# Expert weights split by columns: gate and up projections as two separate products

## The chip, the cores and the metric

The kernel runs on one core of one Trainium2 chip. The core has five engines that run side by side and meet at semaphores: PE (TensorE, matmul), ACT (ScalarE), DVE (VectorE), POOL (GpSimd) and SP (SyncE, which here only issues transfers). Sixteen DMA engines move data between HBM and SBUF. The metric is device time of one execution in microseconds; the median of several executions counts. All arithmetic is float32.

## The reference

Two transformer layers over 1024 image tokens and 256 context tokens, width 1024. Each layer has adaptive norms, a mixer (retention and neighbourhood attention in layer 0, windowed attention in layer 1), and then a mixture of experts, which is the part touched here:

```
grouped_expert_mlp(h, expert, weight, w_gu, w_down):
    # 32 experts, each token goes to 2 of them
    # w_gu:   (32, 1024, 2*512)  columns 0..511 gate, 512..1023 up
    # w_down: (32, 512, 1024)
    gu  = h[rows of expert e] @ w_gu[e]
    y   = (silu(gu[:, :512]) * gu[:, 512:]) @ w_down[e]
    # each row of y is weighted and added to its token
```

An expert has 4 MB of `w_gu` and 2 MB of `w_down`; all 32 are read in each layer.

## The kernel before

The core works through one stage after another, with a meeting of all engines between most of them. The two MoE stages (layer 0 and layer 1) are the longest. Each works on blocks of 128 gathered rows, 25 blocks in layer 0 and 24 in layer 1. `moe_blocks` makes the list by rank of the experts in order of their load. A block is either whole (128 rows of one expert), a pair (64 rows of one, 64 of another), or, in layer 0 only, a main block (96 rows of one expert and 32 of a shared one that stays for three blocks). In layer 1 the order after two whole blocks and a pair is: two whole blocks, one pair, seven times over. Each such round of three blocks needs four experts. In layer 0 the blocks 2 to 8 are pair, whole, pair, whole, pair, whole, whole, and then come rounds of three main blocks and two whole ones (blocks 9 to 11 are the first main ones).

An expert's weights come in three pieces of 2 MB each, called `g`, `u` and `d`, one SP transfer each (`weight_load`, L1747 to L1752). SBUF has six buffers for pieces. The class `Moe` plans which piece goes into which buffer; SP waits (L357) until PE has done the last product that reads the old piece, and then issues the next load. The loads all stand in one queue, in the order of their first use. A piece `d` is one whole matrix, and a partition gets 16 KB of it that lie together in HBM. Of `w_gu`, partition p holds the rows 8p to 8p+7, each of 1024 columns (4 KB). The piece `g` has the rows k = 0 to 3 of each partition, gate and up columns both, and `u` the rows k = 4 to 7. So each is again 16 KB that lie together.

For block b, PE does (in `moe_pe`): `gate(b)` (half of the contraction, both projections, from piece `g`), `turn_gu(b-1)` (transposes of the gated rows, L1769), `turn(b+1)` (transposes of the gathered rows, L1764), `up(b)` (the other half, from piece `u`), `down(b-1)` (from piece `d`). All products are issued at L1759. The gate result builds up in PSUM bank 2, the up result in bank 3, over both halves. ACT then does the silu of bank 2 (L1881), DVE multiplies it with bank 3 (L1951), and `gate(b+1)` may not start before this (semaphore `mul`). DVE copies transposed rows out of PSUM (L1944, L1957) and scales the down product (L1974); POOL gathers rows (L2024) and scatters results (L2031), 512 KB each.

Two other stages load weights in a form in which a partition gets eight pieces of 2 KB that lie apart in HBM: L456 (`ada_w`, `[:, :, c:c + 512]` of `(p k) n`, k = 8) and L845 (`ab_w_in`, `swa_w_in`). Each such transfer is also 2 MB.

Of the kernel before, what the change touches and what calls it, by code (L numbers as in the profile page):

```python
# [24 lines left out]
P = 128  # L25
D = 1024
KC = D // P
# [14 lines left out]
FF = 512  # L42
# [97 lines left out]
def program(nc, A, out):  # L140
    with ExitStack() as ctx:
# [16 lines left out]
        PS = ctx.enter_context(nc.psum_tensor("PS", [P, 8, 512], F32))  # L158

        def R(a, n):  # L160
            return ar[:, a:a + n]
# [98 lines left out]
        piece_at = [SLOT1, SLOT1 + 4096, SLOT1 + 8192, SLOT0, SLOT0 + 4096, SLOT0 + 8192]  # L260
# [24 lines left out]
        def S(name):  # L285

            if name in shared:
                return S(shared[name][0])
            if name not in names:
                names[name] = sem(name)  # L290
            return names[name]

        def done(name, count):


            at = name
            while at in shared:
                at, more = shared[at]
                count = count + more
            return S(name), count  # L300
# [15 lines left out]
        class Moe:  # L316
# [42 lines left out]

            def weights(self, pe, part, b):  # L360

                for i, lo, hi in self.at[part, b]:
                    pe.wait_ge(*done(f"{self.n}_w{self.pieces[i]['buf']}", 16 * self.pieces[i]["fill"]))
                return [(self.buf(i).rearrange("p (k n) -> p k n", k=4), lo, hi) for i, lo, hi in self.at[part, b]]

        n_blk = [len(moe_blocks(l)) for l in range(2)]
        share(("{}_tr", "{}_hbT", "{}_ga", "{}_gu", "{}_silu", "{}_mul", "{}_gt", "{}_guT", "{}_dn", "{}_y"), "m0", "m1", n_blk[0])
# [462 lines left out]
        for before, after in ((pa, pb), (pb, pc)):  # L830
            a, b = before.name, after.name
# [915 lines left out]
        def weight_load(sp, l, part, e, buf):  # L1747
            if part == "d":
                return sp.dma_start(buf, A["expert_w_down"][l, bass.ds(e, 1)].rearrange("e (p k) n -> p (e k n)", k=4))
            k = 0 if part == "g" else 4  # L1750
            return sp.dma_start(buf.rearrange("p (k n) -> p k n", k=4),
                                A["expert_w_gu"][l, bass.ds(e, 1)].rearrange("e (p k) n -> p (e k) n", k=KC)[:, k:k + 4, :])  # L1752

        def block_product(out, lhsT, ws, k, cols, start, stop):

            for w, lo, hi in ws:
                wide = 32 if hi - lo == 96 else hi - lo
                for at, to in ((c, c + wide) for c in range(lo, hi, wide)):
                    mm = nc.tensor.matmul(out[at:to], lhsT[:, at:to], w[:, k, cols], start=start, stop=stop)  # L1759
            return mm  # L1760
# [8 lines left out]
                tr = nc.tensor.transpose(PS[:, 4, k * P:k * P + P], gub[s].rearrange("p (m k) -> p k m", k=4)[:, k, :], ident)  # L1769
            return tr  # L1770

        def half_product(s, half, ws):

            for k in range(4):
                for up in range(2):
                    mm = block_product(PS[:, 2 + up, :], hbT[s][:, 4 * half + k, :], ws, k, slice(up * FF, up * FF + FF),
                                       half == 0 and k == 0, half == 1 and k == 3)
            return mm

        def down_product(s, ws):  # L1780
# [20 lines left out]
        def moe_pe(pe, l):  # L1801
# [9 lines left out]
            def gate(b):  # L1811
                pe.wait_ge(*done(f"{n}_hbT", b + 1))
                if b >= 1:
                    pe.wait_ge(*done(f"{n}_mul", b))
                half_product(b % 2, 0, moe.weights(pe, "g", b)).then_inc(S(f"{n}_ga"), 1)

            def up(b):
                half_product(b % 2, 1, moe.weights(pe, "u", b)).then_inc(S(f"{n}_gu"), 1)

            def turn_gu(b):  # L1820
                pe.wait_ge(*done(f"{n}_mul", b + 1))
# [39 lines left out]
            def block(b):  # L1861
                pe.wait_ge(*done(f"{o}_hb", 16 * b + 16))
                rows_turned(0).then_inc(S(f"{o}_pe"), 1)
                pe.wait_ge(*done(f"{o}_dve", 3 * b + 3))
                pe.wait_ge(*done(f"{o}_w", 48 * b + 48))
                half_product(0, 0, [(R(piece_at[0], 4096).rearrange("p (k n) -> p k n", k=4), 0, P)])
                half_product(0, 1, [(R(piece_at[1], 4096).rearrange("p (k n) -> p k n", k=4), 0, P)]).then_inc(S(f"{o}_pe"), 1)
                pe.wait_ge(*done(f"{o}_dve", 3 * b + 4))
                gated_turned(0).then_inc(S(f"{o}_pe"), 1)
                pe.wait_ge(*done(f"{o}_dve", 3 * b + 5))  # L1870
                down_product(0, [(R(piece_at[2], 4096).rearrange("p (k n) -> p k n", k=4), 0, P)]).then_inc(S(f"{o}_pe"), 1)
            overflow(pe, l, block, first)

        def moe_act(act, l):
            n, nb = f"m{l}", n_blk[l]

            def silu(b):
                act.wait_ge(*done(f"{n}_gu", b + 1))
                if b >= 2:
                    act.wait_ge(*done(f"{n}_mul", b - 1))  # L1880
                nc.scalar.activation(sg[b % 2], PS[:, 2, :], ACT.Silu).then_inc(S(f"{n}_silu"), 1)  # L1881
            for b in range(nb):
                silu(b)

            o = f"v{l}"

            def block(b):
                act.wait_ge(*done(f"{o}_pe", 4 * b + 3))
                nc.scalar.activation(sg[0], PS[:, 2, :], ACT.Silu).then_inc(S(f"{o}_act"), 1)
            overflow(act, l, block)  # L1890

            nc.scalar.activation(ssq[:, 15:16], cst[:, C_ONE:C_ONE + 1], ACT.Sqrt)
# [511 lines left out]
```

## Time and profile before

| | us |
|---|---|
| median of 3 runs | 2780.65 (2780.28 to 2780.67) |
| the profiled execution, its own time | 2780.28 |
| its span in the profile | 2778.5 |
| PE busy | 2639.6 (95%) |
| PE busy at L1759, the expert products | 1029.7 (4608 matmul records) |
| DVE busy | 1061.7 (38%) |
| ACT busy | 552.2 (20%) |
| POOL busy | 244.6 (9%) |
| DMA | 109770 packets, 598.78 MB |
| `w_gu` loads | 128 of 2048 KB, median 12.5 us from issue to landing |
| `w_down` loads | 64 of 2048 KB, median 11.1 us |

Times in the rows are microseconds from the start of the span; the span is 1.8 us shorter than the execution's own time. In the page's table of 40 slices each slice is 69.5 us. The MoE stage of layer 0 lies from about 985 to 1551 us and that of layer 1 from about 2185 to 2723 us.

### The profile page before, as it was taken

What the parts mean: (1) busy time and instruction counts of PE and PEld (TensorE: products, weight loads), DVE (VectorE), ACT (ScalarE), POOL (GpSimd) and SP (SyncE); (2) the same over time, 40 slices, a digit from 0 to 9 for tenths busy, and PEclk for the clock granted to TensorE, in tenths of its full rate; (3) what the DMA queues carried; (4) which work ended last, traced back from release to release, by engine and by line L of the source; (5) the groups of instructions that cost most, each with busy time, mean ns of one, the idle gap of its engine ahead of it and who ended that gap; (6) DMA issues with size and microseconds to landing.
All of it is one profiled execution on the core that took longest, in us unless ns stands there. A gap on an engine that the chain in (4) does not pass through costs nothing.

```text
span 2778.5 us, 34241 instructions
## 1 busy us (share of the span) xinstructions
PE 2639.6 (95%) x13586; PEld 1336.8 (48%) x13586; DVE 1061.7 (38%) x2449; ACT 552.2 (20%) x1145; POOL 244.6 (9%) x348
## 2 busy tenths in 40 slices
PE   6999999999989999999999799899999999999991
PEld 3444456556745544433333354477755444444440
DVE  3322327206736642222222362377746511111115
ACT  2201111116821100000000130288821000000002
POOL 0010200003001110000000000000011000000002
PEclk8999999999999999999999999999999999999996
DMA  9573110206050279999998520300030799999994
GB/s 366 214 268 99 36 38 23 76 0 119 2 229 31 82 305 427 427 395 406 410 393 349 208 75 12 66 3 2 2 139 31 274 401 421 426 423 423 422 400 197
DMA packets 109770, 598.78 MB, mean 216 GB/s; under 512 B 17480, under 2 KB 20768, under 8 KB 84648
## 3 DMA queue, kind: packets, MB, share of 16 engines
q1 hardware_dynamic: 95496, 545.15, 50.4%
q0 software_dynamic: 14112, 51.39, 4.6%
q8 instruction: 111, 1.82, 0.3%
q14 instruction: 51, 0.42, 0.0%
HBM read 554.45 MB, written 42.31 MB: 215 GB/s over the span
## 4 chain that ended last, share of the span: by engine, by line
PE 90%; DVE 3%; DMA 3%; issue 1%; SPq 1%; POOLq 0%; ACT 0%; POOL 0%; DVEq 0%; ACTq 0%
PE PS L1759 36%; PE PS L887 23%; PE PS L1422 8%; PE PS L1237 4%; PE PS L1249 4%; PE PS L1260 4%; PE PS L1764 2%; PE PS L577 1%; PE PS L1397 1%; PE PS L1769 1%; PE PS L1441 1%; DVE ar L2141 1%; DMA h2d<-ar 1%; PE PS L773 1%; DMA ar<-in_expert_w_gu_dram 1%
## 5 line engine op out<-in xcount | busy, mean ns | idle before, releaser
L1759 PE MATMUL PS<-ar 128*32 128x512 f32 (+2 forms) x4608 | 1029.7, 594 | 9.6 <-DMA ar<-in_expert_w_gu_dram 3.0
L1759 PEld LDWEIGHTS PS<-ar 128*32 128x32 f32 (+2 forms) x4608 | 379.1, 138 | 622.3 <-issue 613.9
L887 PE MATMUL PS<-ar 128*128 128x512 f32 (+1 forms) x1600 | 674.1, 577 | 0.8 <-ACT ar L689 0.8
L887 PEld LDWEIGHTS PS<-ar 128*128 128x128 f32 x1600 | 298.8, 190 | 331.5 <-issue 325.7
L1422 PE MATMUL PS<-ar 128*128 128x512 f32 x576 | 255.7, 598 | 0.6 <-DVEq L416 0.6
L1881 ACT ACTIVATE ar<-PS 128x512 f32<-128x512 f32 x49 | 29.3, 597 | 1066.7 <-PE PS L1759 1066.7
L1291 DVE CUSTOM_DVE_ANT_0 ar<-PS,ar 128x640 f32<-128x640 f32 (+2 forms) x208 | 158.0, 797 | 204.3 <-POOL ar L1207 133.5
L1422 PEld LDWEIGHTS PS<-ar 128*128 128x128 f32 x576 | 107.5, 191 | 123.6 <-issue 122.8
L1346 ACT ACTIVATE ar<-ar 128x641 f32<-128x641 f32 (+4 forms) x208 | 159.7, 773 | 0.8 <-DVE ar L1291 0.8
L1974 DVE TENSOR_TENSOR ar<-PS,ar 128x1024 f32<-128x1024 f32 x49 | 60.0, 1225 | 250.3 <-PE PS L1759 145.2
L1951 DVE TENSOR_TENSOR ar<-PS,ar 128x512 f32<-128x512 f32 x49 | 33.9, 692 | 313.4 <-ACT ar L1881 313.4
L1335 ACT ACTIVATE ar<-PS 128x512 f32<-128x512 f32 (+1 forms) x208 | 133.6, 655 | 73.1 <-PE PS L1249 68.7
L1237 PE MATMUL PS<-ar 64*128 64x256 f32 (+1 forms) x800 | 133.9, 453 | 11.9 <-DVE ar L1291 10.7
L1957 DVE COPY ar<-PS 128x512 f32<-128x512 f32 x49 | 33.9, 692 | 287.5 <-PE PS L1769 287.5
L1249 PE MATMUL PS<-cst,ar 128*128 128x128 f32 x944 | 128.6, 281 | 0.9 <-DVE ar L1301 0.6
L1260 PE MATMUL PS<-ar 128*64 128x128 f32 x1888 | 126.0, 279 | 0.0
L1249 PEld LDWEIGHTS PS<-cst,ar 128*128 128x128 f32 x944 | 102.6, 142 | 42.2 <-issue 33.9
L2031 POOL DMA_INDIRECT yd<-ar x49 | 48.0, 980 | 729.6 <-DVE ar L1974 729.6
L1260 PEld LDWEIGHTS PS<-ar 128*64 128x64 f32 x1888 | 101.3, 137 | 17.2 <-issue 16.8
L1301 DVE TENSOR_SCALAR ar<-ar 128x640 f32<-128x640 f32 (+2 forms) x208 | 104.5, 544 | 3.7
L984 DVE TENSOR_TENSOR ar<-PS,ar 128x512 f32<-128x512 f32 (+1 forms) x40 | 25.5, 637 | 185.1 <-PE PS L887 185.1
L1237 PEld LDWEIGHTS PS<-ar 64*128 64x128 f32 x800 | 70.4, 191 | 47.0 <-DVE ar L1291 15.1
(233 smaller groups left out, 1857.9 us busy)
## 6 DMA issues: line engine op xcount, KB each, us to landing
ar<-in_expert_w_gu_dram SPq DMA_DIRECT2D x128, 2048.0 KB, 12.5
ar<-in_expert_w_down_dram SPq DMA_DIRECT2D x64, 2048.0 KB, 11.1
ar<-in_ada_w_dram SPq DMA_DIRECT2D x24, 2048.0 KB, 13.5
ar<-yd SPq DMA_DIRECT2D x36, 512.0 KB, 7.1
ar<-in_ab_w_in_dram SPq DMA_DIRECT2D x7, 2048.0 KB, 9.5
h2d<-ar SPq DMA_DIRECT2D x18, 512.0 KB, 2.6
ar<-in_swa_w_in_dram SPq DMA_DIRECT2D x3, 2048.0 KB, 10.1
ar<-mod SPq DMA_DIRECT2D x3, 1536.0 KB, 7.8
```

What stands on the lines that cost most here:

```text
L887: mm = nc.tensor.matmul(out_, lhs, rhs, start=(k == 0), stop=(k == KC - 1))
L1237: mm = nc.tensor.matmul(score_cols(a, half, at, keys.shape[1]), u["q"][rows_], keys[rows_], start=True, stop=True)
L1249: tr = nc.tensor.transpose(turned_cols(to, P), xat[layer][2 * (i % 3) + a][:, c * P:c * P + P], ident)
L1260: mm = nc.tensor.matmul(slot_of(i)[64 * a:64 * a + 64], half["vs"][c], ptb[layer][i % 2][:, turned_at(a, half["n"]) + c * P:][:, 0:P], sta ...
L1291: nc.vector.tensor_tensor_reduce(out=xat[layer][b][:, 0:w], in0=score_cols(a, half, half["segs"][0][1], w), in1=half["bias"], scale=-SCALE ...
L1301: nc.vector.tensor_scalar(x, x, sums[:, b + a:b + a + 1], None, ALU.mult).then_inc(S(f"{n}_n"), 1)
L1335: nc.scalar.activation(ptb[layer][i % 2][:, at:at + w], turned_cols(at, w), ACT.Copy).then_inc(S(f"{n}_pt"), 1)
L1346: nc.scalar.activation(x, x, ACT.Exp, bias=amx[:, b:b + 1], scale=-1.0, accum_out=sums[:, b:b + 1]).then_inc(S(f"{n}_e"), 1)
L1422: mm = nc.tensor.matmul(PS[:, 2 + half, :], mixed(i, k), WO[l][:, k, half * 512:half * 512 + 512], start=(k == 0), stop=(k == KC - 1))
L1759: mm = nc.tensor.matmul(out[at:to], lhsT[:, at:to], w[:, k, cols], start=start, stop=stop)
L1764: tr = nc.tensor.transpose(PS[:, k // 4, (k % 4) * P:(k % 4 + 1) * P], hb[s].rearrange("p (m k) -> p k m", k=KC)[:, k, :], ident)
L1974: V.tensor_tensor(yb[b % 2], down_out, row, ALU.mult).then_inc(S(f"{n}_y"), 1)
```

## The change

The two pieces of `w_gu` are cut by columns and not by rows of the contraction. Piece `g` now has the gate columns of all eight k, piece `u` the up columns of all eight. Each is still 2 MB in the same buffer, issued at the same place in SP's queue. A partition's 16 KB now come as eight runs of 2 KB that lie 4 KB apart in HBM. `gate(b)` is now the whole gate product and `up(b)` the whole up product. The silu waits for `gate(b)` alone; `gate(b)` waits for the silu of the block before, and `up(b)` for its multiplication.

```diff
             def weights(self, pe, part, b):
+                k = 4 if part == "d" else KC
...
-                return [(self.buf(i).rearrange("p (k n) -> p k n", k=4), lo, hi) for i, lo, hi in self.at[part, b]]
+                return [(self.buf(i).rearrange("p (k n) -> p k n", k=k), lo, hi) for i, lo, hi in self.at[part, b]]
...
-            k = 0 if part == "g" else 4
-            return sp.dma_start(buf.rearrange("p (k n) -> p k n", k=4),
-                                A["expert_w_gu"][l, bass.ds(e, 1)].rearrange("e (p k) n -> p (e k) n", k=KC)[:, k:k + 4, :])
+            c = 0 if part == "g" else FF
+            return sp.dma_start(buf.rearrange("p (k n) -> p k n", k=KC),
+                                A["expert_w_gu"][l, bass.ds(e, 1)].rearrange("e (p k) n -> p (e k) n", k=KC)[:, :, c:c + FF])
...
-        def half_product(s, half, ws):
-
-            for k in range(4):
-                for up in range(2):
-                    mm = block_product(PS[:, 2 + up, :], hbT[s][:, 4 * half + k, :], ws, k, slice(up * FF, up * FF + FF),
-                                       half == 0 and k == 0, half == 1 and k == 3)
+        def gate_product(s, up, ws):
+            for k in range(KC):
+                mm = block_product(PS[:, 2 + up, :], hbT[s][:, k, :], ws, k, slice(0, FF), k == 0, k == KC - 1)
             return mm
...
             def gate(b):
                 pe.wait_ge(*done(f"{n}_hbT", b + 1))
                 if b >= 1:
+                    pe.wait_ge(*done(f"{n}_silu", b))
+                gate_product(b % 2, 0, moe.weights(pe, "g", b)).then_inc(S(f"{n}_ga"), 1)
+
+            def up(b):
+                if b >= 1:
                     pe.wait_ge(*done(f"{n}_mul", b))
-                half_product(b % 2, 0, moe.weights(pe, "g", b)).then_inc(S(f"{n}_ga"), 1)
-
-            def up(b):
-                half_product(b % 2, 1, moe.weights(pe, "u", b)).then_inc(S(f"{n}_gu"), 1)
+                gate_product(b % 2, 1, moe.weights(pe, "u", b)).then_inc(S(f"{n}_gu"), 1)
...
             def silu(b):
-                act.wait_ge(*done(f"{n}_gu", b + 1))
+                act.wait_ge(*done(f"{n}_ga", b + 1))
```

The overflow path (`block` in `moe_pe`) is changed in the same way; no product of it stands among the 4608 records of L1759, since the blocks of the two lists already make up that number.

On PE, these are the products of blocks 1 and 2 of layer 0, before. `m0_w` with a number is a weight buffer, `m0_hbT`, `m0_guT` and `m0_y` are DVE's copies and results, `m0_hb0` a gather.

```order
L1759 MATMUL PS<-ar 128x512 [waits m0_w2,m0_mul,m0_hbT]
L1759 MATMUL PS<-ar 128x512 x7
L1769 MATMUL PS<-cst,ar 128x128 [waits m0_mul]
L1769 MATMUL PS<-cst,ar 128x128 x3
L1764 MATMUL PS<-cst,ar 128x128 [waits m0_hbT,m0_hb0]
L1764 MATMUL PS<-cst,ar 128x128 x7
L1759 MATMUL PS<-ar 128x512 [waits m0_w3]
L1759 MATMUL PS<-ar 128x512 x7
L1759 MATMUL PS<-ar 128x512 [waits m0_w4,m0_guT]
```

Each group of products waits for its buffer, and `gate(1)` for the multiplication too. The same place on PE in the changed kernel, where L1760 is the line of the products, L1770 and L1765 those of the transposes:

```order
L1760 MATMUL PS<-ar 128x512 [waits m0_w2,m0_silu,m0_hbT]
L1760 MATMUL PS<-ar 128x512 x7
L1770 MATMUL PS<-cst,ar 128x128 [waits m0_mul]
L1770 MATMUL PS<-cst,ar 128x128 x3
L1765 MATMUL PS<-cst,ar 128x128 [waits m0_hbT,m0_hb0]
L1765 MATMUL PS<-cst,ar 128x128 x7
L1760 MATMUL PS<-ar 128x512 [waits m0_w3,m0_mul]
L1760 MATMUL PS<-ar 128x512 x7
L1760 MATMUL PS<-ar 128x512 [waits m0_w4,m0_guT]
```

The number and order of the products is the same. The first product of `gate(1)` waits for the silu in place of the multiplication, and the first of `up(1)` has the wait for the multiplication added.

On ACT, the silu of layer 0 before:

```order
L1744 ACTIVATE ar<-ar 128x10
L1881 ACT_TABLE_LOAD
L1881 ACTIVATE ar<-PS 128x512 [waits m0_gu] x2
L1881 ACTIVATE ar<-PS 128x512 [waits m0_mul,m0_gu] x23
L1791 TENSOR_LOAD ar [waits r0_ctl]
```

And in the changed kernel:

```order
L1745 ACTIVATE ar<-ar 128x10
L1881 ACT_TABLE_LOAD
L1881 ACTIVATE ar<-PS 128x512 [waits m0_ga] x2
L1881 ACTIVATE ar<-PS 128x512 [waits m0_mul,m0_ga] x23
L1789 TENSOR_LOAD ar [waits r0_ctl]
```

Each silu waits for the end of `gate` and no longer for the end of `up`.

## Rows read from the trace of the kernel before

**Rows 1.** The page's 40 slices, tenths: PE busy, granted clock, DMA share.

```profile
PE   6999999999989999999999799899999999999991
PEclk8999999999999999999999999999999999999996
DMA  9573110206050279999998520300030799999994
```

**Rows 2.** The page's chain that ended last, by engine and line.

```profile
PE 90%; DVE 3%; DMA 3%; issue 1%; SPq 1%; POOLq 0%; ACT 0%; POOL 0%; DVEq 0%; ACTq 0%
PE PS L1759 36%; PE PS L887 23%; PE PS L1422 8%; PE PS L1237 4%; PE PS L1249 4%; PE PS L1260 4%; PE PS L1764 2%; PE PS L577 1%; PE PS L1397 1%; PE PS L1769 1%; PE PS L1441 1%; DVE ar L2141 1%; DMA h2d<-ar 1%; PE PS L773 1%; DMA ar<-in_expert_w_gu_dram 1%
```

**Rows 3.** Chain in order of time, layer 1: start us, us, what.

```profile
2200.28 1.46 issue
...
2297.92 0.68 PE PS L1769 x4
...
2364.88 0.68 PE PS L1769 x4
...
2366.46 3.58 PE PS L1759 x15
```

**Rows 4.** Chain in order of time, layer 0.

```profile
1001.11 1.46 issue
...
1107.95 17.76 DMA ar<-in_expert_w_gu_dram
...
1125.85 21.02 PE PS L1759 x64
...
1192.86 7.63 PE PS L1759 x65
```

**Rows 5.** MoE stretches: window and its us, busy us of each engine, clock, DMA share, GB/s.

```profile
1125.00:1200.00 75.00, 74.15 (x325) 31.27 (x326) 15.08 (x15) 1.86 (x4) 5.83 (x6) 1.00 1.01 428
2297.92:2364.88 66.96, 66.96 (x230) 28.91 (x229) 11.50 (x12) 1.79 (x3) 5.83 (x6) 1.00 1.00 420
1298.00:1410.00 112.00, 112.00 (x880) 40.49 (x876) 25.13 (x25) 2.99 (x5) 9.72 (x10) 1.00 0.97 390
```

**Rows 6.** The same view, stretches in which L456 and L845 load with 2 KB runs.

```profile
4.00:14.00 10.00, 0.00 (x0) 0.00 (x0) 0.00 (x0) 0.88 (x1) 0.00 (x0) 1.00 1.03 374
32.00:46.00 14.00, 10.07 (x171) 8.40 (x161) 8.04 (x21) 2.00 (x5) 0.00 (x0) 0.74 1.05 388
84.00:98.00 14.00, 14.00 (x84) 7.26 (x86) 3.52 (x11) 6.07 (x16) 0.00 (x0) 1.00 1.05 390
198.00:208.00 10.00, 10.00 (x41) 5.00 (x40) 2.12 (x5) 1.19 (x2) 2.40 (x2) 1.00 1.02 364
46.00:50.00 4.00, 4.00 (x16) 3.09 (x15) 1.52 (x5) 2.58 (x7) 0.00 (x0) 0.52 1.04 399
```

**Rows 7.** Loads of L1751 issued in 1042:1109, 1109:1171, 1169:1171 and 2343:2344.5.

```profile
L1751 SPq DMA_DIRECT2D ar<-in_expert_w_gu_dram x10: 337/337/338, 1042.3 to 1108.0; - x10
...
L1751 SPq DMA_DIRECT2D ar<-in_expert_w_gu_dram x8: 337/338/347, 1116.4 to 1170.0; - x8
...
DMA to landing us min/median/max: 21.0/21.0/21.0
...
L1751 SPq DMA_DIRECT2D ar<-in_expert_w_gu_dram x1: 337/337/337, 2343.7 to 2343.7; - x1
...
DMA to landing us min/median/max: 14.8/14.8/14.8
```

**Rows 8.** The last `d` load of layer 1, and PE where it is used.

```profile
L1749 SPq DMA_DIRECT2D ar<-in_expert_w_down_dram x1: 341/341/341, 2700.8 to 2700.8; - x1
...
DMA to landing us min/median/max: 9.3/9.3/9.3
...
2716.36 7.09 PE L1759 MATMUL PS<-ar 128*64 128x512 f32 x32 [1.45 <-DVE ar L1957]
```

**Rows 9.** Loads of L456 by source line: issue ns min/median/max.

```profile
L456 SPq DMA_DIRECT2D ar<-in_ada_w_dram x24: 545/666/6237, 1.6 to 217.5; - x24
```

**Rows 10.** ACT, DVE and PE at the end of the first block, in order of time.

```profile
1001.15 0.60 ACT L1881 ACTIVATE ar<-PS 128x512 f32<-128x512 f32 x1 [26.22 <-PE PS L1759]
1001.78 0.69 DVE L1951 TENSOR_TENSOR ar<-PS,ar 128x512 f32<-128x512 f32 x1 [5.62 <-ACT ar L1881]
```

**Rows 11.** The page's packet count.

```profile
DMA packets 109770, 598.78 MB, mean 216 GB/s; under 512 B 17480, under 2 KB 20768, under 8 KB 84648
```

More of the change, by code:

```diff
@@ L1865, in block @@
                 pe.wait_ge(*done(f"{o}_w", 48 * b + 48))
-                half_product(0, 0, [(R(piece_at[0], 4096).rearrange("p (k n) -> p k n", k=4), 0, P)])
-                half_product(0, 1, [(R(piece_at[1], 4096).rearrange("p (k n) -> p k n", k=4), 0, P)]).then_inc(S(f"{o}_pe"), 1)
+                gate_product(0, 0, [(R(piece_at[0], 4096).rearrange("p (k n) -> p k n", k=KC), 0, P)])
+                gate_product(0, 1, [(R(piece_at[1], 4096).rearrange("p (k n) -> p k n", k=KC), 0, P)]).then_inc(S(f"{o}_pe"), 1)
                 pe.wait_ge(*done(f"{o}_dve", 3 * b + 4))
```

## The prediction

> **What bounds the kernel now.** I read the 40 slices first. PE stands at 9 in nearly all of them at full clock, and in the two MoE stages (slices 15 to 22 and 32 to 39) the DMA row stands at 9 beside it [rows 1]. The chain that ended last agrees: 90% of it is PE, 36% the expert products at L1759, and only 3% DMA [rows 2]. So PE sets the pace, but here with a DMA side that is as full. The windows say how full: 428 GB/s at a DMA share of 1.01 where the loads queue up, which I take as the full rate of this form of load, and 420 GB/s in a round of three blocks in layer 1 [rows 5]. What matters is therefore how much service time a load takes, and how early it lands before PE wants it.
>
> That margin is small. In layer 1 the second up piece of a pair block is issued at 2343.7, lands 14.8 later, at 2358.5 [rows 7], and is used when the chain's row of `up` begins at 2366.46 [rows 3]: 8.0 us of spare. In layer 0 there is a place where it is gone: the chain passes through 17.76 us of a `w_gu` load and PE resumes at 1125.85 [rows 4]. The load issued at 1170.0 lands 21.0 later, at 1191.0 [rows 7], for an `up` that begins at 1192.86 [rows 4]: 1.9 us of spare.
>
> **What the change does on PE, ACT and DVE.** The products keep number, shape and order, so I put their cost at nothing; the turn from two PSUM banks in alternation to one at a time is what the down product already does, and a whole block's three products pass in the chain without a mark between them. The new order lets `gate(b+1)` start before the multiplication of block b. That wait is hidden behind `down(b-1)` for all blocks but one in each layer: after block 0 no down product stands between. There the chain has 1.46 us of "issue" in each layer [rows 3, 4], which is the silu of 0.60 and the multiplication of 0.69 behind it [rows 10]. After the change the silu runs beside the transposes and `up(0)`, and the multiplication (0.69 plus its start) beside `gate(1)`. So the gain is 1.46 in each layer, 2.9 in all, if nothing else is late. What is late next is the weights: in layer 0 the stall at 1125 follows, and PE arriving 1.46 earlier there only waits longer. I count the gain in layer 1 alone, 1.5. The added wait of `up(b)` for the multiplication stands after a whole gate product and never counts. The silu is off the path.
>
> **What it does to the loads.** 128 loads turn from one run of 16 KB per partition to eight of 2 KB. The packet count [rows 11] should rise by 128 x 128 x 7 = 114,688. The kernel already has loads with 2 KB runs, in the first stage. Where those queue up, DMA share 1.05, the windows give 388 and 390 GB/s; the others give 374 and 364, and the one in which 4 KB rows are mixed in gives 399 [rows 6]. A load of 2.097 MB takes 2.097/0.428 = 4.90 us in the old form. In the new form it takes 5.39 at 389, 5.61 at 374, 5.76 at 364 and 5.26 at 399. I take 386, a little under the steady windows because of the dips between transfers: 5.43, so 0.53 more per load, with ends of 0.36 and 0.86. The nearest rows are the two at 388 and 390, since in the MoE stages the queue never empties either.
>
> The Trainium skill (DMA: Bandwidth & Descriptors, Specifications) gives 512 B as the least transfer for line rate, by which 2 KB runs would cost nothing. The same page (Why small descriptors are slow) has some 3 cycles per packet on 32-byte beats; 64 beats and 3 against 512 and 3 makes 4%, an estimate of 5.10 us per load, 0.20 more. By either the kernel would stand where it is, at about 2779 to 2781. The rows of this trace, 388 and 390 against 428, speak for a larger price than both.
>
> **Layer 1.** A round of three blocks lasts 66.96 us on PE (2297.92 to 2364.88 [rows 3]). It needs four experts, so 8 gate or up loads and 4 down loads, and three gathers and three scatters of 0.524 MB (1.22 us each). Now: 12 x 4.90 + 6 x 1.22 = 66.1, so 0.8 us of margin. After: 66.1 + 8 x 0.53 = 70.4, so 3.4 us over. Seven rounds make 24.0. Of this the spare at the end is taken off: the last down load lands at 2700.8 + 9.3 = 2710.1 and is used at 2716.36 [rows 8], 6.3. And 1.5 for the first block. So 24.0 - 6.3 - 1.5 = 16.2 us longer. The spare of 8.0 must be used up first, so the early rounds stay at 67 us and PE starts to wait in about the third or fourth.
>
> **Layer 0.** From 1042 to 1109 SP issues ten gate or up loads [rows 7] with the DMA engines full, and their end is the stall at 1125. The stall grows by 10 x 0.53 = 5.3. The next eight, up to the one issued at 1170.0, add 4.2 less the spare of 1.9: 2.3. From there on the rounds have three main and two whole blocks with six experts: 390 GB/s over 112 us [rows 5] is 43.7 MB, 102.1 us of service at 428; with 12 x 0.53 it is 108.5, under 112, so it is hidden. Layer 0: 7.6 us.
>
> **Sum.** 2780.28 of the profiled execution + 16.2 + 7.6 = 2804.1; that execution is 0.4 under the median, so **2804.5 us**. At the lower price of 0.36 layer 1 gives 7 x (2.9 - 0.8) - 7.8 = 6.9 and layer 0 3.6 + 1.0 = 4.6, so 2792. At 0.86 layer 1 gives 7 x (6.9 - 0.8) - 7.8 = 34.9, layer 0 8.6 + 5.0 = 13.6 and some 1 us in its main rounds, so 2830.
>
> **Rivals.**
> *The first-block gain without a price.* The stall after block 0 goes in both layers and the runs of 2 KB are as quick as those of 16 KB in this stage. It speaks for it that the 2 KB runs of one expert's row come here only 4 KB apart, where those of the first stage lie further apart. Against it: the steady 388 and 390 at a DMA share over 1. It would give 2780.65 - 2.9 = 2777.7. The point from which it turns is a price at which round and service are equal: up to 0.8/8 = 0.1 us per load layer 1 has room in every round, up to (0.8 + 6.3/7)/8 = 0.2 the spare covers it. Between, layer 0 takes back 10 x 0.1 to 10 x 0.2. So 2777 to 2782: not slower, and by less than what can be told. The two sections of the Trainium skill's page DMA: Bandwidth & Descriptors named above lead to this case.
>
> *SP's queue as the bound.* A 2 KB form takes SP 545 to 666 ns to issue against 337, and one of the L456 issues took 6237 ns [rows 7, 9]: SP stood because the transfers ahead filled the queue. If the queue holds only about two such loads, each new one is written late and leaves a gap of some 0.3 us (the difference of 0.2 to 0.3 in the issue, no longer hidden). The price becomes 0.53 + 0.3 = 0.83, and layer 1 gives 7 x (6.6 - 0.8) - 7.8 = 32.8, layer 0 8.3 + 4.7 = 13: 2826. Against it: at 32 to 46 us the share is 1.05 with the same blocking.
>
> *The change does not do what it says to the transfers*, that is, the runs are merged or the packets stay at 16 KB. The code leaves no way for that, since the columns lie apart; I give it nothing.
>
> **How the numbers follow.** A change under 0.2% (5.6 us) can't be told from none in this kernel. Forecast, price 0.36 to 0.7 (2792 to 2817): 0.74. SP's queue or slower runs (2817 to 2832): 0.12. No or little price: 0.14, of which 0.10 ends within 5.6 us of before, 0.02 just above it and 0.02 faster by more. So faster 0.02, same 0.10, slower 0.88. For the range of 8 in 10 I leave out the top beyond 2824 and the cases under 2786: 2786 to 2824.
>
> **What would show it.** Right: packets near 224,000; in the MoE windows a DMA share above 1.01 with GB/s near 400 (two thirds of the bytes at 386, the rest at 428); PE idle at the products with DMA of `w_gu` as releaser, some 24 us over the 3.0 of now, in layer 0 before the first main blocks, in layer 1 at up and gate products of the later pair blocks and of the last block; the 1.46 at block 0 gone; all other stages at the same length. Wrong: if the MoE windows still show 425 or more with the full count of packets, the price is not there; if the share falls under 1 while PE waits for weights, it is SP's queue; if PE is idle after ACT or DVE, I have mistaken the order.

## The result and the profile after

The changed kernel takes 2823.55 us (median of 4 runs, 2822.18 to 2826.71); the kernel before took 2780.66 beside it. The ratio is 1.0156, 95% interval 1.0144 to 1.0170. It is slower by 42.9 us, where 23.9 were forecast. Its profiled execution took 2823.77 us, with a span of 2822.0, that is 43.5 over the span before.

The changed kernel's page: the slices of PE and DMA, the packets, the chain that ended last, the group of expert products, and the issues of `w_gu`.

```profile
PE   6999999999989999999999799899999999999992
...
DMA  9673110206060299999999520300030899999995
...
DMA packets 224458, 598.78 MB, mean 212 GB/s; under 512 B 17480, under 2 KB 20768, under 8 KB 215720
...
PE 78%; DMA 11%; SPq 5%; DVE 3%; issue 2%; POOLq 0%; POOL 0%; ACT 0%; DVEq 0%; ACTq 0%
...
L1760 PE MATMUL PS<-ar 128*32 128x512 f32 (+2 forms) x4608 | 1042.0, 601 | 36.0 <-DMA ar<-in_expert_w_gu_dram 32.4
...
ar<-in_expert_w_gu_dram SPq DMA_DIRECT2D x128, 2048.0 KB, 20.4
```

The packets rose by 114,688 from [rows 11], exactly the eight runs in place of one. The chain, 90% PE before [rows 2], is now 78% PE, with 11% DMA and 5% SP's queue. PE sits idle 32.4 us at the expert products until a `w_gu` load has landed, and a load takes 20.4 us from issue to landing in the median, against 12.5.

Windows of the changed kernel in the two MoE stages (us, busy us by engine, clock, DMA share, GB/s):

```profile
1125.00:1200.00 75.00, 73.03 (x260) 31.16 (x260) 15.07 (x15) 1.79 (x3) 5.83 (x6) 0.96 1.04 403
1300.00:1410.00 110.00, 105.75 (x749) 39.46 (x750) 21.98 (x22) 2.39 (x4) 7.78 (x8) 0.97 1.02 379
2300.00:2400.00 100.00, 97.04 (x339) 42.05 (x339) 17.24 (x18) 2.98 (x5) 8.74 (x9) 0.98 1.04 402
```

In [rows 5] nearly the same stretches had, in this order, 428 GB/s at a share of 1.01, 390 at 0.97, and 420 at 1.00. The share has gone up and the rate has gone down: DMA engines that are busier and move less.

Where PE waits (engine, line, releaser: us in total, times, longest), first for 985 to 1590 us, then for 2185 to 2790:

```profile
PE PS L1760 <- DMA ar<-in_expert_w_gu_dram: 18.2, 10, 3.4
...
PE PS L1760 <- DMA ar<-in_expert_w_gu_dram: 14.1, 6, 3.1
```

From the first expert product to the end of the last down product, layer 0's stage went from 565.4 to 587.6 us and layer 1's from 538.5 to 555.8. Layer 0's stage also begins 3.7 us later (989.2 against 985.5), and the last stage keeps its length. 22.3 + 17.3 + 3.7 = 43.3 of the 43.5 us between the two spans.

The chain of the changed kernel in the stretch 1290 to 1340 shows what a stall looks like. Before, this stretch of the chain was products and transposes without a gap.

```profile
1281.81 18.42 DMA ar<-in_expert_w_gu_dram
1300.23 0.14 issue
1300.37 22.84 PE PS L1760 x144
```

The load lands at 1300.23 and the up product starts 0.14 later. PE had stood for 3.34 us. It is a main block in the middle of layer 0, the place that the forecast called hidden.

A stall costs more than its idle time. The windows of the stall and of the two stretches behind it:

```profile
1297.00:1300.37 3.37, 0.03 (x2) 0.03 (x1) 1.22 (x1) 0.00 (x0) 0.96 (x1) 1.00 1.06 431
1300.37:1306.37 6.00, 6.00 (x41) 2.01 (x45) 0.00 (x0) 0.00 (x0) 0.00 (x0) 0.72 0.99 391
1306.37:1312.00 5.63, 5.63 (x35) 2.21 (x28) 1.88 (x2) 0.00 (x0) 0.00 (x0) 1.00 1.05 387
```

While PE stands, the DMA engines are full (share 1.06). When PE goes on, its granted clock is 0.72 for 6 us, that is, a part of them at the lower level of 1.2 GHz; then it is 1.00 again. The same follows half of the sixteen waits for `w_gu`, and never happens in the two MoE stages of the kernel before. So the same 4608 products kept PE busy for 1042.0 us, where it was 1029.7:

```profile
L1759 PE MATMUL PS<-ar 128*32 128x512 f32 (+2 forms) x4608 | 1029.7, 594 | 9.6 <-DMA ar<-in_expert_w_gu_dram 3.0
```

Of the 43 us, 26.4 are thus idle time at the products (36.0 less 9.6) and 12.3 are products that ran longer; 3.7 lie ahead of layer 0's stage.

### The profile page after: what moved, and what is told of

It reads as the page before. It is cut to its first block, busy times and chain, and to the rows that moved or that the text cites. A ratio compares the mean times of both kernels' runs of the same rounds, so it can differ in the third digit from the quotient of the medians.

```text
span 2822.0 us, 34265 instructions
## 1 busy us (share of the span) xinstructions
PE 2656.4 (94%) x13586; PEld 1346.8 (48%) x13586; DVE 1061.9 (38%) x2449; ACT 552.0 (20%) x1145; POOL 244.7 (9%) x348
## 4 chain that ended last, share of the span: by engine, by line
PE 78%; DMA 11%; SPq 5%; DVE 3%; issue 2%; POOLq 0%; POOL 0%; ACT 0%; DVEq 0%; ACTq 0%
PE PS L1760 26%; PE PS L888 23%; DMA ar<-in_expert_w_gu_dram 9%; PE PS L1423 8%; PE PS L1238 4%; PE PS L1250 4%; PE PS L1261 4%; SPq L1752 4%; PE PS L1398 1%; PE PS L578 1%; PE PS L1765 1%; PE PS L1442 1%; DVE ar L2141 1%; PE PS L774 1%; PE PS L860 1%
## 5 line engine op out<-in xcount | busy, mean ns | idle before, releaser
L1760 PE MATMUL PS<-ar 128*32 128x512 f32 (+2 forms) x4608 | 1042.0, 601 | 36.0 <-DMA ar<-in_expert_w_gu_dram 32.4
L1760 PEld LDWEIGHTS PS<-ar 128*32 128x32 f32 (+2 forms) x4608 | 387.2, 139 | 653.7 <-issue 646.7
L1423 PEld LDWEIGHTS PS<-ar 128*128 128x128 f32 x576 | 107.6, 191 | 123.9 <-issue 123.1
## 6 DMA issues: line engine op xcount, KB each, us to landing
ar<-in_expert_w_gu_dram SPq DMA_DIRECT2D x128, 2048.0 KB, 20.4
ar<-in_ada_w_dram SPq DMA_DIRECT2D x24, 2048.0 KB, 13.5
```

The costliest lines, as they stand in the source:

```text
L1423: mm = nc.tensor.matmul(PS[:, 2 + half, :], mixed(i, k), WO[l][:, k, half * 512:half * 512 + 512], start=(k == 0), stop=(k == KC - 1))
```

## The experiments

Most experiments lay `expert_w_gu` out in HBM in another way, so that the loads differ only in where their runs lie or how long they are. The values are the reference's; unused columns or rows stand between them. Two questions were open: whether the order of the products or the form of the loads costs the time, and why layer 0 lost three times what was forecast.

**One part alone: the new order, with loads of 16 KB runs.** The gate and the up columns of a partition are put together in HBM.

```diff
+ # host: reshape(2, EXP, P, KC, 2, FF).transpose(0, 1, 2, 4, 3, 5)
- .rearrange("e (p k) n -> p (e k) n", k=KC)[:, :, c:c + FF]
+ .rearrange("e (p u q) n -> p (e u) (q n)", u=2, q=4)[:, c // FF, :]
```

> The changed kernel with its new products and waits, but w_gu lies in HBM so that the gate columns of a partition's eight rows, and then the up columns, are 16 KB in one piece each: every piece is again one run of 16 KB per partition. Theory T: the waits of 1.46 us behind the first block go and nothing else moves: 2777.7 us, MoE stages 564 and 537. Rival O: slower than 2781, with PE idle after ACT or DVE in the MoE stages.

Measured: 2777.83 us, ratio 0.9987 (0.9978 to 0.9997). The gap of 1.46 us behind block 0 is gone in both layers (each of the two stages reaches its second gate product 1.6 us sooner). Theory T holds: the order is a small gain, and the whole loss is in the loads.

**The other part alone: the old order, with 2 KB runs.** Each half row of 2 KB is followed by 2 KB unused, so that the eight runs of a load are 4 KB apart and the partitions 64 KB.

```diff
+ # host: each half row of 512 padded to 1024
+ return sp.dma_start(buf.rearrange("p (r n) -> p r n", r=8),
+     ....rearrange("e (p k) (u n) -> p (e k u) n", k=KC, u=2)[:, 2 * k:2 * k + 8, 0:FF])
```

> The kernel before with its own products and waits, but every w_gu piece comes in runs of 2 KB that lie 4 KB apart. To make such runs of the same data, each half row (gate or up columns) of w_gu is laid out in HBM with 512 unused columns behind it. Theory T (the whole loss is the transfers' form): the time of the changed kernel and a little more, since the wait of 1.46 us at the first block of each layer is back: 2823 to 2828 us; MoE stages 587 us in layer 0 and 556 to 559 in layer 1. Rival O (a part of the loss comes from the new order of the products, because the silu and multiplication now stand differently to the PSUM banks, or from SP's waits): clearly under 2820, the rest of the 43 us missing.

Measured: 2809.71 us, ratio 1.0105 (1.0088 to 1.0122). Layer 0's stage is 10.3 us longer than before and layer 1's 16.2. So the runs alone cost 29 us, and layer 1 is as forecast; but the changed kernel loses 14 us more than this one, nearly all in layer 0. Theory T asked for 2823 or more and missed by 13 us. The number is that of rival O, but e2_order has shown that the order is not its reason. What else differs between the two kernels is where the runs lie.

**The changed kernel with padded rows.** Rows of 1024 columns become 1088, so that the runs are 4352 bytes apart.

```diff
+ # host: np.pad(w_gu, ((0, 0), (0, 0), (0, 0), (0, 64)))
```

> The changed kernel with w_gu laid out in HBM with rows of 1088 columns, 64 of them unused: the same 2 KB runs, now 4352 bytes apart, and partitions 34816 apart and not 32768. In the changed kernel a w_gu load that meets empty DMA engines runs at some 240 GB/s for its first 4.5 us and lands after 9.9 us (the old form: 7.2), while such loads of the first stage, whose rows are 14336 or 24576 bytes, are slow for only some 1.5 us. Theory A1 (the slow begin comes from the addresses, all partitions a power of two apart): lone loads land after 8.1 to 8.5 us, the MoE stage of layer 0 falls from 588 us to some 577, that of layer 1 stays at 553 to 556, the total is 2808 to 2813. Theory A2 (the slow begin belongs to the form of the transfer, whatever the addresses): nothing moves, 2823 us, lone loads 9.9 us.

Measured: 2814.39 us, ratio 1.0114 (1.0097 to 1.0131); layer 0's stage 582.0, layer 1's 553.3. The count and size of the runs is the changed kernel's, and 9 us of its loss are gone. Where the runs lie in HBM counts. Theory A1 holds for layer 1 and for the first load of the stage (8.2 us to landing), but layer 0's stage is 5 us longer than it said.

**The kernel before with the same padding**, so that a load is four runs of 4 KB.

```diff
- [:, k:k + 4, :]
+ [:, k:k + 4, 0:2 * FF]
```

> The kernel before with w_gu laid out in HBM in rows of 1088 columns, 64 of them unused: each piece is the same four rows per partition, in four runs of 4 KB in place of one of 16 KB; products and waits as before. Theory P (a price per packet: packets of 4 KB take 159 ns and four of them 636 where one of 16 KB takes 611, so 0.2 us per load): layer 1 has room for 0.1 us per load in each round and 6 us of spare, so its stage grows by 0 to 1 us, layer 0 by 2 to 3 us: 2781 to 2785. Rival Q (the price goes with the use of runs at all, by addresses or by the begin of a load): 2800 or more.

Measured: 2786.07 us, ratio 1.0020 (1.0010 to 1.0030): 5.4 us for runs of 4 KB. The window 2300 to 2400 of this kernel moves 416 GB/s at a share of 1.02, between the old form and the 402 of 2 KB runs. Theory P, by a price per packet, is near: layer 1's stage grows by 0.9 us as it said, layer 0's by 4.9 where it said 2 to 3.

**The new order on the addresses of e1_runs.** Is it the order, after all, that makes layer 0 worse once loads are late?

```diff
+ # host: sixteen padded rows to a partition, gate in rows 0 to 7, up in 8 to 15
+ [:, c // FF * KC:c // FF * KC + KC, 0:FF]
```

> The changed kernel's order of the products, with expert_w_gu laid out on the addresses of e1_runs: sixteen padded rows of 4 KB to a partition (64 KB), the gate half in the first 2 KB of rows 0 to 7, the up half in those of rows 8 to 15, so that a load is 8 runs of 2 KB, 4 KB apart. e1_runs had these addresses with the old order (2809.7 us; layer 0's expert stage 575.7 us, layer 1's 554.6). Theory A: the order of the products only takes away its own wait (1.6 us a layer, as in e2_order), and the changed kernel's larger loss in layer 0 (587.6 us) comes from its addresses or the form of its loads: 2807 us (2804 to 2810), layer 0's stage 573 to 575, first load of that stage landing after 7.8 us. Rival B: with loads this late the new order itself costs more in layer 0 (a half is asked for as one row of eight products): stage 582 to 588, total 2815 to 2822.

Measured: 2807.62 us, ratio 1.0100 (1.0084 to 1.0117); layer 0's stage 576.2 (1 us above the range expected), layer 1's 552.8. Theory A holds: with the products in the same order as in the changed kernel, layer 0 is 11.4 us shorter. What differs is only where the runs lie.

The difference shows in the first load of the stage, which meets an empty queue. The window is the 4 us that begin 2.4 us after its issue. Before, the changed kernel, and e6_order_runs, in that order:

```profile
987.50:991.50 4.00, 4.00 (x11) 1.75 (x10) 0.74 (x5) 0.00 (x0) 0.00 (x0) 1.00 1.01 434
```

```profile
990.00:994.00 4.00, 4.00 (x10) 1.71 (x9) 1.91 (x6) 0.00 (x0) 0.00 (x0) 1.00 0.96 253
```

```profile
991.70:995.70 4.00, 4.00 (x10) 1.74 (x10) 1.58 (x5) 0.00 (x0) 0.00 (x0) 1.00 1.05 403
```

All three have busy DMA engines. In the changed kernel they move 253 GB/s, in e6_order_runs 403, which is what both reach with a full queue (402 and 404 in 2300 to 2400). A 2 KB run of the changed kernel is thus as quick as another when loads queue up, and much slower when one begins alone. Its first load lands 9.9 us after its issue; before, it took 7.2.

The slow kind comes back all through layer 0. Cut into windows of 1 us, 991 to 1551 has 51 windows in the changed kernel in which the DMA share is 0.90 or more and yet less than 340 GB/s are moved; e6_order_runs has 16 and the kernel before 17. In layer 1 (2215 to 2715) it is 6, 2 and 4. What these windows fall short of 402 GB/s makes 14.4 us in layer 0 of the changed kernel and 4.1 in e6_order_runs. In the changed kernel two groups of them, at 1230 to 1257 and at 1328 to 1352, lie ahead of the stalls that end at 1300 and 1396. A part of the first group, in the changed kernel and then in e6_order_runs:

```profile
1253.00:1258.00 5.00, 5.00 (x52) 1.56 (x48) 0.15 (x1) 0.00 (x0) 0.13 (x1) 1.00 0.96 288
```

```profile
1253.00:1258.00 5.00, 5.00 (x54) 1.45 (x47) 0.00 (x0) 0.00 (x0) 0.00 (x0) 1.00 1.03 400
```

**The changed kernel with a ninth, unused row in each partition.** The runs stay 4 KB apart, the partitions are 36 KB apart, and the load's 1024 runs no longer lie at one even distance.

```diff
+ # host: reshape(2, EXP, P, KC, 2 * FF), padded to KC + 1 rows
- k=KC)[:, :, c:c + FF]
+ k=KC + 1)[:, 0:KC, c:c + FF]
```

> The changed kernel with an unused ninth row of 4 KB behind the eight rows of each partition, so that the runs of a load are 4 KB apart as before but the partitions 36 KB instead of 32 KB, and the load is no longer one even row of 1024 runs. Theory C (the even form of the load, whose issue takes 542 to 595 ns against 372 to 398 ns of the uneven ones, or the 32 KB between partitions, is what makes a load on an empty queue slow): the first load of layer 0's stage lands after about 7.8 us instead of 9.9, issue about 390 ns, total 2807 to 2812. Rival D (runs 4 KB apart are enough to slow the load): 9.9 us, total 2818 to 2824.

Measured: 2815.56 us, ratio 1.0127 (1.0110 to 1.0144); layer 0's stage 581.0; 354 GB/s in the window of the first load. It falls between the two theories: 8 us of the loss go with the ninth row, and 8 remain over e6_order_runs. The issue time is not what sets it apart from e6_order_runs: 418 ns in the median here and 402 there.

**The changed kernel on its own addresses, each load issued in two halves** of four rows to a partition.

```diff
+ sp.dma_start(to[:, 0:4], rows[:, 0:4, c:c + FF]).then_inc(inc, 16)
+ return sp.dma_start(to[:, 4:8], rows[:, 4:8, c:c + FF])
```

> The changed kernel on its own addresses, but each gate or up load issued as two transfers, of rows 0 to 3 and 4 to 7 of every partition. Neither is one even row of runs any more. Theory C (the even form of the load is slow on an empty queue): the first load of layer 0's stage lands after about 8 us from its first issue instead of 9.9, layer 0's stage 574 to 580, total 2807 to 2814. Rival D (the addresses, runs 4 KB and partitions 32 KB apart, are slow): 9.9 us or more, stage 586 to 590, total 2821 to 2827.

Measured: 2813.48 us, ratio 1.0113 (1.0096 to 1.0130); layer 0's stage 580.6; 377 GB/s in the first window, against 253. The same bytes at the same addresses, and 10 us less: the even form of the one transfer is part of the cause, and the addresses alone are not it.

**The changed kernel with runs 8 KB and partitions 64 KB apart, in even form.**

```diff
+ # host: each row of 1024 followed by 1024 unused columns
```

> The changed kernel with each row of expert_w_gu followed by 1024 unused columns: runs 8 KB apart, partitions 64 KB, still one even row of 1024 runs. Theory C (the even form): first load after 9 to 10 us, issue 542 to 595 ns, layer 0's stage 582 to 588, total 2815 to 2824. Rival D (the addresses of the changed kernel alone are slow): first load after about 7.8 us, stage near the 576 of e6_order_runs, total 2807 to 2811.

Measured: 2823.31 us, ratio 1.0146 (1.0129 to 1.0163); first load after 9.4 us, 285 GB/s. As slow as the changed kernel, with the partitions 64 KB apart as in the quickest one. (Its profiled execution lies 9 us above the median, so its stage lengths are not compared.) Together:

| kernel | form | runs, partitions apart | GB/s, first load | slow windows, 991 to 1551 | median us |
|---|---|---|---|---|---|
| changed | even | 4, 32 KB | 253 | 51 | 2823.55 |
| e12_even8k | even | 8, 64 KB | 285 | 51 | 2823.31 |
| e3_pitch | even | 4.25, 34 KB | 396 | 14 | 2814.39 |
| e7_ninth | uneven | 4, 36 KB | 354 | 33 | 2815.56 |
| e11_two | uneven, halves | 4, 32 KB | 377 | 32 | 2813.48 |
| e6_order_runs | uneven | 4, 64 KB | 403 | 16 | 2807.62 |

Slow windows are counted as above. The slower the start on an empty queue and the more slow windows, the longer the kernel. One row does not fit: e3_pitch has a quick start and 14 slow windows, and is still 6.8 us longer than e6_order_runs, 5.8 of them in layer 0's stage. What costs them is open.

**Half the dose.** The up half in 2 KB runs, the gate half in one run of 16 KB.

```diff
+ if part == "g":
+     return sp.dma_start(buf, rows[:, KC:KC + 4, :].rearrange("p k n -> p (k n)"))
+ return sp.dma_start(buf.rearrange("p (k n) -> p k n", k=KC), rows[:, 0:KC, 0:FF])
```

> The changed kernel's order; the up half as 8 runs of 2 KB (4 KB apart), the gate half as one run of 16 KB; 48 KB to a partition. So 24 loads of a layer carry the price of 0.53 us instead of 48. Theory A (the spare is used first, then the price shows in full): layer 1 loses 24 times 0.53 less 6.3 = 6.4 us against e2_order, stage 543 us; layer 0 loses 0 to 5; total 2785 to 2791. Rival B (the loss goes with the number of priced loads): half of the changed kernel's losses, 9.5 us in layer 1 (stage 546) and 12 in layer 0 (stage 575), total 2800.

Measured: 2787.42 us, ratio 1.0018 (1.0008 to 1.0028). Layer 1's stage is 540.1 us, 3.3 over e2_order where 6.4 or 9.5 were expected; layer 0's is 571.2, 8.5 over, more than the 0 to 5 expected. In total 9.6 us for half the priced loads, against 29.8 for all of them in e6_order_runs (2807.62 less 2777.83), so the loss is far from proportional: the spare is used first. The expectation for layer 1 had left out the 0.8 us of margin in each of the seven rounds and counted 24 loads. A round has four up loads, and 7 x (4 x 0.53 - 0.8) - 6.3 = 2.9, close to the 3.3 measured. In layer 0, 8.2 of the 8.5 us come by block 9 and 0.2 in the main rounds. By the forecast's own sum half the price gives 2.9 up to there (5 x 0.53, and 4 x 0.53 less 1.9), so the spare of the first nine blocks is smaller than the forecast had it.

**The three early loads moved, without the 2 KB runs.** On e2_order; in layer 0 only.

```diff
-            for i in range(3):
-                moe.load(sp, i)
+            if l == 1:
+                first_loads()
...
                 if l == 0 and i == 1:
                     load_rows(0)
+                    first_loads()
```

> e2_order with the first three expert loads of layer 0 issued behind the second store of h2 rows instead of ahead of the first. In the kernel before, the chain holds 18.8 us of that first store (796.96 to 815.96 us), issued while 6 MB of these loads are on their way. Theory A: the store lands within some 5 us once only the loads of x are ahead of it, the chain loses 10 to 15 us: 2766 us (2762 to 2770). Rival B: what the chain waits for there is the rows of x or another transfer of the same burst, and the gain is under 3 us: 2775 to 2778. In both the three loads still land over 100 us before they are used.

Measured: 2766.75 us, ratio 0.9951 (0.9935 to 0.9968): faster than both kernels. In the kernel before the chain has one row for the first store of h2 rows:

```profile
796.96 18.84 DMA h2d<-ar
```

It stood behind the loads of x and 6 MB of weights, the first of which is used at 985.5. Moved, the store no longer stands in the chain, which in 776.90 to 825 is PE alone, and layer 0's stage begins at 974.7 instead of e2_order's 986.4.

**The same move in the changed kernel.**

```diff
+            if l == 1:
+                first_loads()
...
+                    first_loads()
```

> The changed kernel with the first three expert loads of layer 0 behind the second store of h2 rows, as in e9_later. Theory A: the 3.7 us by which the changed kernel enters layer 0's stage late come from these three loads, on which SyncE stands 21.46 us instead of 8.14 so that the first store starts 4.6 us late: the move takes away the 11.1 us that it took from e2_order and most of the 3.7 too, total 2809 us (2808 to 2811), and layer 0's stage begins within 1 us of e9_later's 974.7. Rival B (the 3.7 us are of another origin): 11 us less, total 2812.5, stage begins near 978.

Measured: 2809.24 us, ratio 1.0096 (1.0079 to 1.0114), 14.3 us less than the changed kernel; e9_later is 11.1 less than e2_order. The four executions lie in two pairs (2805.9 and 2806.1, 2812.4 and 2813.3), so the median alone does not tell 2809 from 2812.5. The start of layer 0's stage, 977.4, missed the 1 us asked for. But this profiled execution was 2.5 us late before any of these loads was issued, as SP's row for the load of x shows, e9_later first:

```profile
777.93 1.23 SPq L1383 DMA_DIRECT2D ar<-in_x_dram  x1
...
796.32 13.92 SPq L1395 DMA_DIRECT2D h2d<-ar  x2
```

```profile
780.39 1.38 SPq L1383 DMA_DIRECT2D ar<-in_x_dram  x1
...
799.01 13.69 SPq L1395 DMA_DIRECT2D h2d<-ar  x2
```

Counted from that row, the stage begins 196.8 us later in e9_later and 197.0 in e10_after_later. Without the move it is 208.2 in e2_order and 210.5 in the changed kernel (and 206.9 in the kernel before). So the difference between the two forms is there with the early loads in front of the store, and gone with them behind it. It does not depend on where the runs lie: in the other kernels whose gate loads have runs of 2 or 4 KB it is 210.3 to 211.5.

## Why the prediction was wrong

The direction and the cause came out as reasoned, and layer 1 nearly in size. The size of the whole was wrong: 2823.55 lies 19 us over the 2804.5, at the very end of the range of 2786 to 2824 (the fourteen executions on record have a median of 2824.1). Four steps failed; they are marked. Most of the missing time is in layer 0, for which 7.6 us were forecast and 22.3 measured.

*The price of a load.* Forecast 5.43 us for 4.90. With 402 GB/s in the window 2300:2400, two thirds of the bytes at x and one third at the old 428, x is 390 GB/s and the load 5.38 us: 0.48 more where 0.53 was taken. (This is an estimate. Against the 423 of e2_order in the same window it is 0.39.) The rows at 388 and 390 [rows 6] were the right neighbours. By the Trainium skill (DMA: Bandwidth & Descriptors, Specifications) 2 KB runs are well above the size that it gives for line rate. The windows with a full queue do not agree: 402 to 404 GB/s with 2 KB runs in two of three loads, 414 with one of three, 423 in the same window of e2_order.

*Layer 1.* Forecast +16.2, measured +17.3. The first stall is at the up product of block 8, in the second of the seven rounds, where the third or fourth was forecast. e1_runs, whose loads have no slow start, lost 16.2 without the gain of 1.6 of the new order, with its first stall of more than 1 us at block 11, in the third round. The mechanism is right, and the closeness is partly luck: at 0.48 the same sum gives 7 x (8 x 0.48 - 0.8) - 7.8 = 13.5, near the 14.3 of e6_order_runs, and the price taken a little too high stood in for 3.0 us that the next steps explain.

*The order of the products.* Forecast: the gap of 1.46 goes in each layer and only layer 1 keeps the gain. Both gaps went, and e2_order shows that nothing else hung on the order.

*Layer 0, its main rounds: the first step that failed.* The prediction put the service of a round at 108.5 us of 112 and called it hidden. It had counted 43.7 MB at 428 GB/s, 0.91 of the round. The row itself gave a DMA share of 0.97 where a full queue has 1.01 [rows 5]: the engines were busy 0.97/1.01 = 0.96 of the round, 107.6 us, and 12 x 0.53 more make 114, over the 112. The rate of a whole round is an average over transfers of several kinds; the share already has each at its own time. The round was misread too: the block list has one whole block between the main blocks 9 to 11, 13 to 15 and 17 to 19, and two only behind these. Such a round of four blocks lasts 89.6 us and needs five experts. 0.96 x 89.6 = 86.0, and 10 x 0.48 more make 90.8, so it is 1.2 us over. e1_runs and e6_order_runs show the price without the slow start. The window 1300 to 1410 of the latter:

```profile
1300.00:1410.00 110.00, 109.24 (x806) 40.74 (x799) 23.58 (x24) 2.98 (x5) 8.73 (x9) 1.00 1.03 395
```

The share has gone to 1.03, so the round is full. The blocks of the main rounds lose 2.5 us here (1.7 at block 13 and 0.8 at block 17), and those up to block 9 lose 9.9 where 7.6 was forecast: 12.4 for the layer before the gain of 1.6. That is 5 us of what was missing. Half the dose agrees for the main rounds: 86.0 + 5 x 0.48 = 88.4 is under 89.6, and they lost 0.2. In the changed kernel the blocks up to 9 lose 12.0 us and the main rounds, called hidden, 11.9.

*One price for every load: the second step that failed.* The prediction reasoned that "in the MoE stages the queue never empties either" and took the price of a full queue for all. In layer 0 the queue runs short again and again: of the 560 windows of 1 us in 991 to 1551 of the changed kernel, 49 have a DMA share under 0.90, of the 500 in 2215 to 2715 only 21. A load that begins then is slow: the first one of the stage moved at 253 GB/s in its window, not at 390. Layer 0's stage is 11.4 us longer than in e6_order_runs, layer 1's, where the queue is fuller, only 3.0. The slow windows give 14.4 - 4.1 = 10.3 us of shortfall in layer 0 and 1.1 in layer 1, so the size and the layer fit. That these windows belong to loads on a short queue is inferred from where they lie, and e3_pitch shows that they are not the whole of what a layout can cost.

*The products at no cost: the third.* The prediction put the cost of the products at nothing, since their number, shape and order stay. But they took 12.3 us longer, and after half of the stalls PE's granted clock was at its lower level for a while. (The waits for `w_gu` alone came to 29.4 us over the 3.0 of before, where some 24 were forecast.) In e6_order_runs, with six stalls of 11.8 us in layer 0 against ten of 18.2, they took 6.2 longer:

```profile
L1761 PE MATMUL PS<-ar 128*32 128x512 f32 (+2 forms) x4608 | 1035.9, 598 | 27.9 <-DMA ar<-in_expert_w_gu_dram 24.2
```

So of the 14.4 us that the two MoE stages of the changed kernel have over those of e6_order_runs, 8.1 are idle time at the products (36.0 less 27.9) and 6.1 are the slower products. Where the DMA side is full in any case, slower products only take the place of idle time. How much of the 12.3 us is a loss of its own no run separates.

*All other stages at the same length: the fourth.* Layer 0's stage begins 3.7 us late. SP's queue in the changed kernel around the three early loads:

```profile
780.07 21.46 SPq L1752 DMA_DIRECT2D ar<-in_expert_w_gu_dram  x3
801.58 20.03 SPq L1391 DMA_DIRECT2D h2d<-ar  x2
```

and in the kernel before:

```profile
779.65 8.14 SPq L1751 DMA_DIRECT2D ar<-in_expert_w_gu_dram  x3
796.96 23.05 SPq L1390 DMA_DIRECT2D h2d<-ar  x2
```

SP stands 21.46 us at loads that took 8.14 before, and the store behind them goes out 4.6 us later. POOL, which waits for its landing, goes on 1.6 us later (817.54 against 815.96). The prediction asked who is queued behind a slower issue only inside the MoE stages. By 978 PE is 2.1 us late. In this kernel most of the rest comes at 980 to 985, where PE warms up on twelve products. The windows of before and of the changed kernel:

```profile
980.00:985.00 5.00, 3.95 (x15) 1.76 (x13) 4.60 (x5) 0.00 (x0) 2.00 (x1) 1.00 0.66 206
```

```profile
980.00:985.00 5.00, 5.00 (x8) 2.07 (x7) 4.86 (x5) 0.00 (x0) 3.74 (x2) 0.60 0.34 104
```

The granted clock was 1.00 before and 0.60 here, part of the stretch at the lower level of 1.2 GHz, and the twelve products took 7.74 us instead of 5.40. What PE did ahead of it is the same in both, some 2 us later. The low clock showed in six of the other kernels with the early loads in front too (0.50 to 0.68) and not in e2_order, e8_half or e6_order_runs (1.00). It is not needed for the late start either: e6_order_runs, at 1.00, waits 1.89 us for a gather there instead and begins its stage at 990.6, later than the changed kernel (1.7 us of it were there at the load of x). What decides the clock there is open.

*The rival of SP's queue* gave 2826, closer to what was measured than the forecast, and the chain has 5% of SPq. It was still not the mechanism. Its own sign was a DMA share under 1 while PE waits; in the stall before 1300.37 it is 1.06. In e6_order_runs SP's issue takes 402 ns in the median in place of 588, and layer 1 is only 3.0 us shorter. SP stands because the engines are full. That the longer issue costs a little where the queue runs short is not ruled out: e3_pitch, with 572 ns, is the kernel whose extra time is unexplained.

*The rival without a price* gave 2777.7 and is what e2_order measured, 2777.83, with the old runs. With the new ones it was wrong.

## What to carry to other kernels

Where transfers of several kinds share a stage, take the room that is left from the DMA share, set against the share of a full queue, and not from the bytes at the best rate. A price from a full queue holds only for loads that queue up; look at how long the first load of a stage takes, and lay weights out so that a partition's part of a load is one run. Where PE is going to stall, look at its granted clock behind each stall as well: the same products took 12 us more here. And when a load becomes slower to issue, see what stands behind it in every stage, also where the load itself is needed much later: here a store behind early loads was worth 11 us, more than the change that was studied could gain.

## What the runs showed of the hardware

- Behind a stall PE can be slow for a while: after 3.34 us of waiting at 1300 its granted clock was 0.72 over the next 6 us. Half of the sixteen stalls of the changed kernel were followed by such a stretch.
- With a full queue 2 KB runs cost the same whatever their addresses: 402 to 404 GB/s in 2300 to 2400 in five layouts, against 416 with 4 KB runs and 423 with 16 KB (one third of the bytes in 16 KB runs in all of them).
- On an empty queue the layout decides: 253 GB/s in the 4 us from 2.4 us after the issue with runs 4 KB apart in one even row, 396 with 256 bytes added to each row, 403 to 404 with uneven partitions of 64 KB, 434 with 16 KB runs. Splitting one even transfer into two uneven ones at the same addresses took it from 253 to 377. Why the even form is slow there I can't say. The Trainium skill (DMA: Bandwidth & Descriptors, Latency and other measured facts) tells of row pitches at large powers of two, from 2 MiB up, that slow HBM transfers down, and of 4 KiB of padding that cured it. The pitches here are far smaller, 4 to 64 KB. Padding helped here as well (253 to 396), but a partition pitch of 64 KB was slow in one form (285) and full rate in another (403), so the pitch alone does not explain these runs.
- The even form takes SP longer to issue: 572 to 590 ns in the median in the changed kernel, e3_pitch and e12_even8k, 398 to 418 in the uneven ones of the same size. No run separates what that costs by itself.
